# One list of pieces per engine, in place of one list for all three, in the mixers of a two-layer hybrid step

**Profiler page.** The page is one execution under the profiler, slowest core; times in us unless marked ns, Lnnn a source line. Parts: engine busy times, 40 slices in busy tenths (PEclk is TensorE's granted clock), DMA queues, the critical chain, the costliest instruction groups (busy, mean ns, idle before and its releaser), DMA issues.

```text
span 1607.8 us, 19723 instructions
## 1 busy us (share of the span) xinstructions
PE 1520.3 (95%) x7058; PEld 1165.1 (72%) x7058; DVE 1164.7 (72%) x1222; ACT 917.5 (57%) x791; POOL 70.9 (4%) x113
## 2 busy tenths in 40 slices
PE   6797988999999788999999999999999999999998
PEld 3463456888755645788888888888888888888876
DVE  1353655444546465788889889888888888888998
ACT  1213133444322322777777877777777777777774
POOL 1510000000000000000000000000000000000200
PEclk9989999999999897999999999999999999999999
DMA  9959988875596584899999999999999999999994
GB/s 359 327 130 413 332 274 256 280 237 191 171 367 157 207 292 163 351 377 369 395 378 372 382 377 368 392 376 369 396 372 366 395 378 373 387 376 353 395 403 162
DMA packets 192825, 523.26 MB, mean 325 GB/s; under 512 B 10880, under 2 KB 71456, under 8 KB 187656
## 3 DMA queue, kind: packets, MB, share of 16 engines
q1 hardware_dynamic: 167440, 493.39, 83.4%
q0 software_dynamic: 7024, 18.63, 3.4%
q10 hardware_dynamic: 18312, 10.60, 2.3%
HBM read 505.50 MB, written 17.08 MB: 325 GB/s over the span
## 4 chain that ended last, share of the span: by engine, by line
PE 82%; DVE 8%; ACT 5%; issue 3%; DMA 2%; SPq 0%; DVEq 0%; ACTq 0%
PE PS L603 21%; PE PS L605 21%; PE PS L604 21%; PE PS L718 5%; PE PS L609 5%; DVE parts L2047 3%; PE PS L933 2%; PE PS L684 2%; DMA ring<-in_w_in 2%; ACT arena L1277 1%; ACT parts L1440 1%; PE PS L623 1%; PE PS L748 1%; DMA ring<-in_ada_w 1%; PE PS L732 1%
## 5 line engine op out<-in xcount | busy, mean ns | idle before, releaser
L2047 DVE TENSOR_TENSOR parts<-ring,parts 128x2048 fp32r<-128x2048 f32 x336 | 765.6, 2290 | 103.6 <-ACT parts L1440 100.5
L1440 ACT ACTIVATE parts<-ring 128x2048 fp32r<-128x2048 f32 x336 | 644.3, 1920 | 218.4 <-PE PS L605 218.4
L603 PE MATMUL PS<-parts 128*128 128x512 f32 x1608 | 634.5, 395 | 8.5 <-DVE parts L1686 4.1
L605 PE MATMUL PS<-parts 128*128 128x512 f32 x1608 | 628.0, 391 | 0.0
L604 PE MATMUL PS<-parts 128*128 128x512 f32 x1608 | 627.5, 390 | 0.0
L603 PEld LDWEIGHTS PS<-parts 128*128 128x128 f32 x1608 | 302.5, 188 | 76.5 <-DVE parts L2047 9.3
L605 PEld LDWEIGHTS PS<-parts 128*128 128x128 f32 x1608 | 302.3, 188 | 64.6
L604 PEld LDWEIGHTS PS<-parts 128*128 128x128 f32 x1608 | 302.7, 188 | 61.7 <-issue 0.2
L1600 DVE TENSOR_TENSOR parts<-ring,parts 128x2048 fp32r<-128x2048 f32 x33 | 75.6, 2290 | 52.6 <-PE PS L605 49.8
L718 PE MATMUL PS<-ring,xnT 128*128 128x420 f32 (+1 forms) x240 | 92.6, 538 | 1.4 <-DMA ring<-in_w_in 1.4
L1218 ACT ACTIVATE parts<-ring 128x2048 fp32r<-128x2048 f32 x33 | 63.0, 1915 | 29.8 <-PE PS L605 29.8
(11 more groups left out here) (315 smaller groups left out, 906.9 us busy)
## 6 DMA issues: line engine op xcount, KB each, us to landing
ring<-in_moe_w SPq DMA_DIRECT2D x336, 1024.0 KB, 7.0
ring<-in_ada_w SPq DMA_DIRECT2D x40, 1024.0 KB, 6.3
ring<-in_w_in SPq DMA_DIRECT2D x32, 840.0 KB, 10.5
ring<-in_ffn_w SPq DMA_DIRECT2D x44, 512.0 KB, 5.4
ring<-in_w_out SPq DMA_DIRECT2D x16, 1024.0 KB, 8.0
ring<-in_ffn_w SPq DMA_DIRECT2D x11, 1024.0 KB, 4.8
expert_rows<-zeros ACTq DMA_DIRECT2D x17, 512.0 KB, 4.9
ring<-in_ada_w SPq DMA_DIRECT2D x16, 512.0 KB, 11.4
```

The lines of the kernel that those rows point to most:

```text
L603: mm(out, s_hi, m_hi, start=start, stop=False)
L605: return mm(out, s_lo, m_hi, start=False, stop=stop)
L1440: A(w_hi(j), slot(n), ACT.Copy).then_inc(hi_ready, 1)
L2047: TT(w_lo(j, 3), slot(W0 + j), w_hi(j).bitcast(f32), ALU.subtract).then_inc(split_done, 1)
```

**Timings so far.**

| | before |
|---|---|
| time, median of 3 (lowest to highest) | 1614.12 us (1610.63 to 1615.0) |
| time of the profiled execution | 1609.34 us |
| its span | 1607.8 us |
| TensorE (PE) busy | 1520.3 us, 95% |
| VectorE (DVE) busy | 1164.7 us, 72% |
| ScalarE (ACT) busy | 917.5 us, 57% |
| PE busy from 60 to 260 us (mixer of layer 0, with what joins it to the FFN) | 168.4 us |
| PE busy from 440 to 640 us (mixer of layer 1, with what joins it to the experts) | 171.4 us |
| HBM over the span | 325 GB/s |

**Reference program.**

```python
for l in range(2):
    for s in (context, latent):
        mod = silu(c_s) @ ada_w[l] + ada_b[l]                  # 1024 x 6144
        sh1, sc1, g1, sh2, sc2, g2 = split(mod, 6)
        h = (rms_norm(x) * (1 + sc1) + sh1) @ w_in[l]          # input projection, 1024 x 2080
        oa = attention(qa, ka, va, sinks)                      # A: grouped queries; latent also reads the cache
        ob = mlstm(bq, bk, bv, gates, forward and backward)    # B: matrix memory
        oc = attention(rms(cq @ wuq), rms(ckv @ wukv), ...)    # C: latent attention, low rank
        x = x + g1 * (concat(oa, ob, oc) @ w_out[l])           # output projection, 1024 x 1024
        x = x + g2 * (swiglu(xn2) if l == 0 else top2_of_8_experts(xn2))
```

**Patch.** TensorE, ScalarE and VectorE each get a list of their own for each layer. The loads follow TensorE's list. The pieces themselves, their instructions and their semaphores stay as they are.

```diff
--- before.py
+++ after.py
@@ -36,15 +36,27 @@
 
 
 
-ORDER = {0: """
-i1 i1 A0 A0 A0 i1 A0 B0 i1 B0 i1 i1 n1 B0 i1 B0 B0 t0 t0 i1 C0 t0 a C0 i1 C0 a a a a i1 C0 g1 a C0 a C0 a C0
-a A1 l1 a A1 a a A1 c1 o0 a a A1 B1 a B1 a B1 a o0 B1 B1 a a C1 t1 C1 t1 t1 C1 a o0 a o0 a a a C1 a C1 a o0
-C1 r0 r0 a C1
-""", 1: """
-A0 i1 A0 i1 A0 A0 B0 B0 i1 B0 i1 B0 i1 i1 n1 B0 t0 i1 C0 t0 t0 i1 C0 i1 C0 i1 c1 A1 C0 A1 C0 g1 l1 C0 A1 C0
-A1 o0 B1 a B1 a B1 a B1 o0 B1 a C1 t1 C1 t1 t1 C1 o0 a a o0 C1 a C1 a o0 r0 r0 C1 a C1
-"""}
-PLAN = [ORDER[l].split() for l in range(2)]
+PE_ORDER = [x.split() for x in ("""
+i1 A0 A0 i1 A0 i1 A0 B0 i1 B0 i1 B0 i1 i1 B0 i1 B0 i1 C0 C0 i1 C0 a a a a C0 C0 a a a a C0 a C0 A1 a A1 a a a
+A1 A1 a B1 B1 a o0 B1 a a B1 o0 B1 a a C1 C1 C1 a a o0 o0 a a a C1 C1 a a o0 C1 C1 a
+""", """
+A0 i1 A0 i1 A0 i1 A0 B0 B0 i1 B0 i1 B0 i1 B0 i1 i1 C0 C0 i1 i1 C0 A1 A1 C0 C0 A1 C0 A1 B1 C0 B1 o0 B1 a B1 o0
+B1 a a C1 C1 C1 a a o0 o0 a C1 C1 a a o0 C1 a C1
+""")]
+ACT_ORDER = [x.split() for x in ("""
+A0 i1 A0 A0 i1 i1 A0 B0 i1 B0 B0 i1 i1 i1 B0 B0 i1 i1 C0 C0 i1 C0 a a a a C0 g1 C0 a a a a C0 a A1 A1 C0 a a
+a a A1 A1 B1 a B1 a o0 B1 a a B1 o0 B1 C1 a a C1 a C1 o0 a o0 a a C1 a C1 a a C1 o0 C1 a
+""", """
+A0 i1 A0 i1 i1 A0 A0 B0 i1 B0 i1 B0 B0 i1 B0 i1 C0 i1 C0 i1 i1 C0 A1 C0 g1 A1 C0 A1 C0 C0 B1 B1 o0 B1 A1 B1 a
+o0 B1 a C1 C1 a o0 a C1 a o0 C1 a C1 a a o0 C1 a C1
+""")]
+DVE_ORDER = [x.split() for x in ("""
+A0 A0 A0 A0 B0 B0 n1 B0 B0 B0 t0 C0 t0 C0 t0 C0 a a a a a C0 g1 C0 a a a C0 a C0 A1 l1 a A1 a a a A1 c1 A1 B1
+a a B1 a o0 B1 a B1 o0 B1 a a t1 C1 C1 t1 t1 a o0 C1 a C1 o0 a C1 a a a a o0 C1 r0 C1 a r0
+""", """
+A0 A0 A0 A0 B0 B0 B0 B0 B0 n1 t0 C0 t0 C0 t0 C0 A1 A1 C0 g1 l1 C0 c1 A1 C0 A1 B1 C0 B1 o0 B1 B1 o0 a B1 a t1
+C1 a t1 t1 C1 C1 o0 a o0 a a C1 C1 a a o0 r0 C1 r0 a C1
+""")]
 
 
 CONST = {}
@@ -329,7 +341,7 @@
             for i in range(10 if l else 0):
                 in_load(l, 0, i // 2, i % 2)
             at_piece = {}
-            for token in PLAN[l]:
+            for token in PE_ORDER[l]:
                 i = at_piece[token] = at_piece.get(token, -1) + 1
                 if token == "i1":
                     in_load(l, 1, i // 2, i % 2)
@@ -351,7 +363,9 @@
             early_of.append(g_ada)
             assert at_piece["i1"] == 9 and at_piece["o0"] == 4 and at_piece["a"] % 9 == 8
             assert [at_piece[x] for x in ("A0", "A1", "B0", "B1", "C0", "C1")] == [3, 3, 4, 4, 6, 6]
-            assert [at_piece[x] for x in ("t0", "t1", "n1", "g1", "l1", "c1")] == [2, 2, 0, 0, 0, 0] and at_piece["r0"] == 1
+            assert [DVE_ORDER[l].count(piece) for piece in ("t0", "t1", "n1", "g1", "l1", "c1", "r0")] == [3, 3, 1, 1, 1, 1, 2]
+            for piece in ("A0", "A1", "B0", "B1", "C0", "C1", "o0", "a"):
+                assert PE_ORDER[l].count(piece) == ACT_ORDER[l].count(piece) == DVE_ORDER[l].count(piece)
             for i in range(4):
                 out_load(l, 1, i)
             if l == 0:
@@ -1385,7 +1399,7 @@
                 pieces = {"i1": in_proj(l, 1), "a": ada, "o0": out_proj(l, 0),
                           "A0": group_A(l, 0), "B0": group_B(l, 0), "C0": group_C(l, 0),
                           "A1": group_A(l, 1), "B1": group_B(l, 1), "C1": group_C(l, 1)}
-                for token in PLAN[l]:
+                for token in ACT_ORDER[l]:
                     if token in pieces:
                         next(pieces[token])
                     elif token == "g1":
@@ -1951,7 +1965,7 @@
                 pieces = {"a": ada, "o0": out_proj(l, 0), "r0": residuals(l, 0), "t0": tail_B(l, 0), "t1": tail_B(l, 1),
                           "A0": group_A(l, 0), "B0": group_B(l, 0), "C0": group_C(l, 0),
                           "A1": group_A(l, 1), "B1": group_B(l, 1), "C1": group_C(l, 1)}
-                for token in PLAN[l]:
+                for token in DVE_ORDER[l]:
                     if token in pieces:
                         next(pieces[token])
                     elif token == "n1":
```

**Estimate beforehand.** TensorE, busy 1520.3 of 1607.8 us, was taken to bound the kernel. Savings of 3 + 1 + 2 + 4 = 10 us, plus 3 for copies, less 3 for missing filler, gave 1604 us, 8 times in 10 between 1592 and 1613.

**Effect.** The kernel now needs 0.81% less time.

| | before | after |
|---|---|---|
| time, median of 7 (lowest to highest) | 1614.12 us (1607.47 to 1615.01) | 1597.55 us (1593.17 to 1604.11) |
| ratio after to before, 95% interval | | 0.9919 [0.9898, 0.9939] |
| time of the profiled execution, its span | 1609.34, 1607.8 us | 1598.65, 1597.1 us |
| TensorE busy | 1520.3 us | 1516.1 us |
| first i1 of layer 0 to the FFN's first product | 171.0 us | 160.2 us |

The medians lie 16.6 us apart; the ratio with its interval, by which gains are given from here on, makes it 13.1 us of 1614.12 (9.8 to 16.5). In the profiled executions all of the difference lies in layer 0's mixer (10.8 us); layer 1's is 0.7 us longer. In the table, the FFN's first product is that of the context stream.

The account below looks back on a forecast made before the run.

Parts of the forecast that it names:

- time saved in a mixer reaches the end whole: Both mixers: what is saved there shortens the kernel in full, as the experts follow in sequence.
- A projection between the first attention's scores and transposes covers 3 us of a 3.9 us wait: Layer 0, first attention: an input projection of about 2.8 us covers most of the 3.9 us wait behind the exponentials.
- One more step of the modulation rows (`a`) takes 1 of 3.4 us in the second attention: Layer 0, second attention: one more ada piece on TensorE is worth 1 us of its 3.4 us wait.
- 2 of 3.4 us of waits on the ring go: Layer 0: the last input projection no longer sits behind four ada loads, so about 2 of 3.4 us go.
- 3 us from small waits on copies: Mixers, TensorE: small waits on copies shrink, adding 3 us to the gain.
- 3 us for pieces that follow each other without filler: Mixers, TensorE: pieces that now follow each other with no filler cost 3 us of the gain.
- VectorE's latent norms out of the way give 4 us in layer 1: Layer 1: second stream's latent norms move behind the copy and maximum; some 4 us of a 6.1 us TensorE wait go.
- Slower, 1620 us, by pairs of group C's pieces back to back, each with its copy exposed, and a ring that fills in bursts: Latent attention: back-to-back pairs expose about 1.5 us copies eight times, ring fills in bursts: 1620 us; chance of slower 0.11.

**Why the prediction was right in its total, and where its steps missed.**

The forecast was 1604 us, 10 us less; measured were 1597.55 us, by the ratio 13.1 us less (9.8 to 16.5), within the range of 1592 to 1613. The direction was right, and so was the thought that time saved in a mixer reaches the end whole. The split was not: it gave 6 us to layer 0 and 4 us to layer 1, and layer 0's lists alone brought 13.9 us (8.9 to 18.7), layer 1's alone 2.7 us (0.6 to 4.8, which still has the 4). For layer 0's idle time on TensorE the sum was close: in the profiled executions it fell by 5.6 us (24.8 to 19.2 in the whole mixer). That the total is near is in part luck: in these executions layer 1's 4 us did not come, and 6.2 us of busy time in layer 0's first half, which the sum did not have, came in their place.

The main cause is TensorE's new order in the first half of layer 0's mixer, up to the second attention's scores. That half took 80.8 us before and 69.3 us after, in the profiled executions: TensorE's idle time in it fell from 13.5 to 8.3 us and its busy time from 67.3 to 61.0. With TensorE's new order as one list for all three engines in layer 0, and layer 1 as before, the kernel took 0.9907 of the time before, 15.0 us less (9.0 to 20.8). With TensorE's old order and the new lists on ScalarE and VectorE in that layer it took 1.0047. That each engine has a list of its own is not what paid in layer 0. That the gain sits in the first half is read from the traces; no run had the new order in one half alone.

- *A projection between the first attention's scores and transposes covers 3 us of a 3.9 us wait.* Right: the wait is 0.84 us. With the first seven tokens of TensorE's order in layer 0 alone changed, which is this step, the kernel gained 4.7 us (1.9 to 7.6); the wait is 3.0 us of it, and the projection behind it ran in 2.99 us in place of 3.80.
- *One more step of the modulation rows (`a`) takes 1 of 3.4 us in the second attention.* The wait went from 3.45 to 2.59 us, but the attention's products with the values, which had two such steps ahead of them, now wait 1.11 us for a copy. Nothing is left.
- *2 of 3.4 us of waits on the ring go.* This step failed: they were 3.4 us and are 3.5 us. The last projection no longer waits behind four modulation steps, but these steps themselves, bunched in fours, now wait for their loads (1.43 and 2.08 us).
- *3 us from small waits on copies.* The term was too small, as two longer waits had not been named: 1.72 us ahead of group B's products with the values, where three projections now stand in place of one, and 3.08 us behind the exponentials of group C of the context stream, where four modulation steps stand in place of one. Both are gone, though 2.08 us of the second came back as a wait on the ring. With the rest of layer 0's lists but without the first seven tokens of TensorE's the kernel gained 8.7 us (5.3 to 12.1).
- *3 us for pieces that follow each other without filler.* Right in kind and about in size: in the first half of layer 0's mixer the scores of group C wait 1.35 us for a copy (0.35 before), its transposes 0.96 us and its up-projection 0.58 us, where neither waited before, 2.5 us more in all.
- *TensorE's clock* was not in the sum at all. In the first half of layer 0's mixer, 6.2 of the 11.5 us are busy time: the same products at a granted clock of 0.98 in place of 0.89. The two levels of that clock are 1.2 and 2.4 GHz. Before, it fell behind the 3.88 us wait (the next projection took 3.80 us, 2.99 at the full clock), and again from 97.7 to 113.7 us (granted clock 0.68), after 18 us of products with no wait that the profile shows; why it fell there is open. Three profiled executions with TensorE's old order there had 0.83 to 0.89, three with the new one 0.98 to 1.00, and with the first seven tokens alone, or all but these, it was 0.90 and 0.95. So the new order and the higher clock go together; how much of it each wait accounts for was not tested. The Trainium skill, "TensorE: Matmul & The Clock Gate", What's actually happening, says that "the default state is throttled, and activity releases the throttle"; the rows agree where the clock fell behind the 3.88 us wait; the fall at 97.7 us came behind no such wait.
- *VectorE's latent norms out of the way give 4 us in layer 1.* The norms did move, but the path from the heads' norms to the first exponential fell only from 7.8 to 7.0 us. ScalarE's new list has the gates' logarithm there, and the two changes of function load two tables of 1.28 us; with the gates' own work that is 3.0 us. An estimate from these rows: without the 3.0 us the path would have taken 4.0 us, 3.8 less than before, which is about the forecast 4. TensorE's 6.1 us wait became 4.6 us, but two waits of 0.9 and 0.5 us beside it became 1.4 and 1.3, so that the trace has no place for the 2.7 us that layer 1's lists brought. A run with the gates moved behind the exponentials was not made, so the price of that one step is read from the trace and not shown by a run. The Trainium skill, "ScalarE: Activation LUTs", What ACT_TABLE_LOAD costs, gives about 1283 ns for a load, as this trace has it, and a drain of about 1380 ns more for each switch; here no such gap stands beside the loads, as the whole of the two switches and the gates is 3.0 us, and it is the trace that counts.
- *Slower, 1620 us, by pairs of group C's pieces back to back, each with its copy exposed, and a ring that fills in bursts.* Both were seen, at the sizes above, and were outweighed.

**What to carry to other kernels.**

Where one engine is the bottleneck and waits, look at its own order first: put a piece of independent work as long as the wait (here 2.8 us of projection into 3.9 us) right behind the product that starts the wait, and check that the piece's data is there. A wait on TensorE can cost more than its length, through the clock of the products behind it (behind the 3.88 us wait six transposes took 1.54 us and a projection 3.80, where they took 0.88 and 2.99 behind 0.84 us), so count busy time as well as idle time when two orders are compared. When an engine gets an order of its own, look at what the move puts on its critical path (two table loads on ScalarE, 1.28 us each) and at what the other engines bring later than it expects (the old order on TensorE with the new lists elsewhere lost 7.6 us).

**What the runs showed of the hardware that was not expected.**

The granted clock differs between executions of one and the same kernel, and the time follows it. Of twelve executions with layer 0's new lists but the old first seven tokens, four at a mean clock of 0.971 to 0.974 took 1610.0 to 1612.2 us, and six at 0.980 to 0.983 took 1597.4 to 1602.5 us. At a like clock (0.972 to 0.974) the kernel before took 1610.8 to 1613.8 us in eleven executions of one call and the whole change 1603.7 and 1604.1 us in two of another call: about 8 us of difference. The whole change also had the higher clock (median 0.979 over seven executions, 0.974 over twenty-three of before). The mean clock does not part the two cleanly: the four longer executions with the old first seven tokens, 1610.0 to 1612.2 us, took hardly less than the kernel before at a like clock.

Part of what the first half of layer 0 gained is lost again in the second half in some executions. With TensorE's new order there, the second half took 90.9 us in one profiled execution and 96.6, 96.6 and 97.8 us in three, with the same idle time (10.8 to 11.0 us) but a clock of 0.94 in the one and 0.86 to 0.88 in the three. With TensorE's old order behind the scores, four profiled executions took 89.5 to 92.4 us there, at 0.92 to 0.96. So the new order of the second half may itself cost some us; the new order in the first half with the old one in the second was not run. What makes the clock fall in one execution and not in another is open: the same wait of 2.59 us is followed by transposes of 1.53 us in one and 2.82 us in another.
